# Delta levels: the transposed inverse moves to the other half of the partitions

## The diff under test

The transpose `TJ[:, 1]` and Y are held on the partitions of half 1 - g instead of g. Y's cells now read half g and write half 1 - g. The two updates read different halves and are issued in turns, head by head: the one of the inverse from half 1 - g to half g, and the one of the transpose from half 1 - g to half 1 - g, so that four cells in a row stand on four different quarters of the array. Level 0 makes the transpose by a matmul with the identity instead of taking the masked block itself, which adds 8 cells for each direction and tile. The accumulator layout becomes 256 contiguous columns for each set of cells. The last subtractions read the transpose from the other half.

```diff
-QUADS = ((0, 0), (2, 1), (1, 0), (3, 1), (2, 0), (0, 1), (3, 0), (1, 1))
+QUADS = tuple((h, g) for h in range(4) for g in range(2))
...
+        def inverse_cells(d, k):
+
+            return heads4(ps_all[:, inverse_bank(d) * 512 + 256 * k:inverse_bank(d) * 512 + 256 * k + 256])
+
+        def start_cells(d, k):
+
+            return heads4(ps_all[:, 512 * k + 256 * d:512 * k + 256 * d + 256])
...
+        def heads4(v):
+
+            return v.rearrange("p (h t) -> p h t", h=4)
...
-                def in_cells(b, at, lhsT, rhs):
+                def in_cells(across, lhsT, rhs):
 
                     for h, g in QUADS:
                         r = half(g)
-                        mm = fp32(cell(b, at, h, r), lhsT[r, h, :], rhs(r, h))
+                        mm = fp32(across[half(1 - g), h, :], lhsT[r, h, :], rhs(r, h))
+                    return mm
+
+                def in_four(across, far, along, near):
+
+                    for h in range(4):
+                        for to, out, (lhsT, rhs) in ((1, across, far), (0, along, near)):
+                            for g in range(2):
+                                mm = fp32(out[half(g ^ to), h, :], lhsT(half(g), h), rhs(half(g), h))
                     return mm
...
-                            pe.wait_ge(dv[o]["tt"].sem, dv[o]["tt"].at(l, TT_TILE * (i - 1) + 1))
+                            pe.wait_ge(dv[o]["tt"].sem, dv[o]["tt"].at(l, TT_TILE * (i - 1) + 2))
...
-                        mm = in_cells(0, 128 * d, b["B0"], lambda r, h: idc[r, :])
+                        mm = in_four(start_cells(d, 1), (lambda r, h: idc[r, :], lambda r, h: b["B0"][r, h, :]),
+                                     start_cells(d, 0), (lambda r, h: b["B0"][r, h, :], lambda r, h: idc[r, :]))
...
-                            in_cells(inverse_bank(d), 0, b["B0" if lv % 2 == 0 else "B1"],
+                            in_cells(inverse_cells(d, 0), b["B0" if lv % 2 == 0 else "B1"],
                                      lambda r, h: b["TJ"][r, 0, h, :]).then_inc(e["y"].sem, 1)
...
-                            in_cells(inverse_bank(d), 128, b["TJ"][:, 1], lambda r, h: b["Y"][r, h, :])
-                            in_cells(inverse_bank(d), 256, b["Y"], lambda r, h: b["TJ"][r, 1, h, :]).then_inc(e["p1"].sem, 1)
+                            y, j = (lambda r, h: b["Y"][r, h, :]), (lambda r, h: b["TJ"][r, 1, h, :])
+                            in_four(inverse_cells(d, 1), (j, y), inverse_cells(d, 2), (y, j)).then_inc(e["p1"].sem, 1)
...
-                            act.copy(b["Y"].rearrange("p (k g) t -> p k (g t)", k=2), cells(inverse_bank(d), 0)[:, 0]).then_inc(e["ye"].sem, 1)
+                            act.copy(b["Y"], inverse_cells(d, 0)).then_inc(e["ye"].sem, 1)
...
-                        ve.tensor_tensor(b["TJ"][:, 0].rearrange("p (k g) t -> p k g t", k=2), id4.rearrange("p (k g) t -> p k g t", k=2),
-                                         cells(0, 128 * d)[:, 0].rearrange("p k (g t) -> p k g t", g=2), ALU.subtract).then_inc(e["tt"].sem, 1)
-                        ve.tensor_tensor(b["TJ"][:, 1], id4, b["B0"], ALU.subtract).then_inc(e["tt"].sem, 1)
+                        for j in range(2):
+                            ve.tensor_tensor(b["TJ"][:, j], id4, start_cells(d, j), ALU.subtract).then_inc(e["tt"].sem, 1)
...
-                                tj = b["TJ"].rearrange("p j (k g) t -> p j k (g t)", k=2)
-                                ve.tensor_tensor(tj, tj, cells(z, 128, 2), ALU.subtract).then_inc(e["tt"].sem, 1)
+                                tj = b["TJ"].rearrange("p j h t -> p (j h t)")
+                                ve.tensor_tensor(tj, tj, bank(z, 512, 256), ALU.subtract).then_inc(e["tt"].sem, 1)
...
-                                    r = half(g)
-                                    w = ve.tensor_tensor(b["TF"][r, :, r].rearrange("p (k g) t -> p k g t", k=2),
-                                                         b["TJ"][r, 1].rearrange("p (k g) t -> p k g t", k=2),
-                                                         cells(z, 256)[r, 0].rearrange("p k (g t) -> p k g t", g=2), ALU.subtract)
+                                    r, o = half(g), half(1 - g)
+                                    w = ve.tensor_tensor(b["TF"][r, :, r], b["TJ"][o, 1], inverse_cells(d, 2)[o], ALU.subtract)
```

More of the change, by code:

```diff
@@ L1716, in _ @@
                 id4 = idc.rearrange("p (o n) -> p o n", o=1).to_broadcast([P, 4, CELL])
-                hx = lambda x: x.rearrange("p (k g) t -> p k (g t)", k=2)
                 cg = lambda x: x.rearrange("p (c g) t -> p c g t", c=2)
@@ L1774, in levels @@
                             if lv < LEVELS - 1:
-                                tj = b["TJ"].rearrange("p j (k g) t -> p j k (g t)", k=2)
-                                ve.tensor_tensor(tj, tj, cells(z, 128, 2), ALU.subtract).then_inc(e["tt"].sem, 1)
+                                tj = b["TJ"].rearrange("p j h t -> p (j h t)")
+                                ve.tensor_tensor(tj, tj, bank(z, 512, 256), ALU.subtract).then_inc(e["tt"].sem, 1)
                             else:
-                                ve.tensor_tensor(hx(b["W"][half(d)]), hx(b["TJ"][half(d), 0]), cells(z, 128)[half(d), 0], ALU.subtract).then_inc(e["tt"].sem, 1)
+                                ve.tensor_tensor(b["W"][half(d)], b["TJ"][half(d), 0], inverse_cells(d, 1)[half(d)], ALU.subtract).then_inc(e["tt"].sem, 1)
                                 for g in range(2):
-                                    r = half(g)
-                                    w = ve.tensor_tensor(b["TF"][r, :, r].rearrange("p (k g) t -> p k g t", k=2),
-                                                         b["TJ"][r, 1].rearrange("p (k g) t -> p k g t", k=2),
-                                                         cells(z, 256)[r, 0].rearrange("p k (g t) -> p k g t", g=2), ALU.subtract)
+                                    r, o = half(g), half(1 - g)
+                                    w = ve.tensor_tensor(b["TF"][r, :, r], b["TJ"][o, 1], inverse_cells(d, 2)[o], ALU.subtract)
                                 w.then_inc(e["tt"].sem, 1)
```

## What the kernel has to compute

```python
lmat = jnp.where(strict, jnp.einsum('bhncd,bhnjd->bhncj', kb, k) * decay, 0.0)
eye = jnp.eye(C, dtype=jnp.float32)
t_inv = lax.linalg.triangular_solve(eye + lmat, jnp.broadcast_to(eye, lmat.shape),
                                    left_side=True, lower=True, unit_diagonal=True)
u = t_inv @ vb
w = t_inv @ (kb * jnp.exp(gc)[..., None])
```

## Baseline

| | |
|---|---|
| time, median of 3 runs | 3149.27 us (3149.17 to 3149.55) |
| the profiled execution's own time, its span | 3141.75 us, 3139.9 us |
| PE, PEld busy | 94%, 88% of the span |
| DVE, ACT, POOL busy | 46%, 26%, 8% |
| mean granted TensorE clock | 0.968 of full speed |
| chain of waits: PE, issue, DVE, ACT | 65%, 24%, 4%, 3% |
| the three 64x64 groups of the levels | 1600 matmul instructions each |
| the delta stage in the first layer | from about 870 to 960 us of the span |

### Its profile

How to read it: one execution, slowest core, us unless ns; L and a number is a source line. 1 busy time by engine, 2 the same in 40 slices (tenths; PEclk the granted TensorE clock), 3 DMA queues, 4 the chain that set the end, 5 groups by cost and what they waited for, 6 DMA issues and landing times.

```text
span 3139.9 us, 58506 instructions
## 1 busy us (share of the span) xinstructions
PE 2950.6 (94%) x24907; PEld 2774.0 (88%) x24907; DVE 1439.3 (46%) x2384; ACT 803.8 (26%) x1167; POOL 247.8 (8%) x297
## 2 busy tenths in 40 slices
PE   4999999898899989999999999998988988999999
PEld 3999999896588889999989999998946878999998
DVE  3434334514676444334354444444166755344344
ACT  2211221323422331212223212123234223222222
POOL 3000000100032100000010000000001311000001
PEclk6999999999899999999999999999989999999999
DMA  7253432112000133543421222221210002211221
GB/s 254 94 187 125 156 107 80 54 55 77 4 6 3 66 124 125 169 160 120 160 80 42 80 80 80 78 69 54 64 44 4 5 14 69 81 57 63 80 80 47
DMA packets 164008, 259.02 MB, mean 82 GB/s; under 512 B 12892, under 2 KB 131908, under 8 KB 163488
## 3 DMA queue, kind: packets, MB, share of 16 engines
q1 hardware_dynamic: 142112, 174.83, 17.1%
q0 software_dynamic: 21760, 82.20, 7.7%
HBM read 253.85 MB, written 3.15 MB: 82 GB/s over the span
## 4 chain that ended last, share of the span: by engine, by line
PE 65%; issue 24%; DVE 4%; ACT 3%; POOLq 1%; DMA 1%; DVEq 1%; POOL 0%; ACTq 0%
PE ps L598 49%; PE ps L585 13%; PE ps L621 2%; POOLq L482 1%; DMA PT<-mod_w 1%; ACT pexp L1303 1%; ACT pTs L1312 1%; PE ps L845 0%; DVE dTF L1781 0%; DVE PT L1422 0%; DVEq L1423 0%; DVE dkdec L1763 0%; DVE dvb L1763 0%; DVE dkbg L1763 0%; DVE dTJ L1756 0%
## 5 line engine op out<-in xcount | busy, mean ns | idle before, releaser
L598 PE MATMUL ps<-hh,uh 128*128 128x320 f32 x3744 | 863.9, 312 | 58.7 <-DVE hl L1449 48.6
L598 PE MATMUL ps<-hl,uh 128*128 128x320 f32 x3744 | 857.5, 310 | 0.0
L598 PE MATMUL ps<-hh,ul 128*128 128x320 f32 x3744 | 857.4, 310 | 0.0
L598 PEld LDWEIGHTS ps<-hh,uh 128*128 128x128 f32 x3744 | 629.2, 189 | 79.3 <-issue 68.0
L598 PEld LDWEIGHTS ps<-hl,uh 128*128 128x128 f32 x3744 | 631.0, 189 | 0.0
L598 PEld LDWEIGHTS ps<-hh,ul 128*128 128x128 f32 x3744 | 630.0, 189 | 0.0
L1414 DVE TENSOR_TENSOR ul<-raw,uh 128x1024 fp32r<-128x1024 f32 x322 | 390.8, 1234 | 338.4 <-ACT uh L1110 322.6
L1459 DVE SCALAR_TENSOR_TENSOR xT<-ps,modT,xT 128x128 f32<-128x128 f32 x736 | 371.2, 547 | 290.8 <-PE ps L598 288.8
L1110 ACT CAST uh<-raw 128x1024 fp32r<-128x1024 f32 x322 | 323.7, 1046 | 500.3 <-PE ps L598 375.3
L1480 DVE SCALAR_TENSOR_TENSOR PT<-ps,PT 128x640 f32<-128x640 f32 x88 | 72.6, 824 | 689.2 <-PE ps L598 689.2
L598 PE MATMUL ps<-gh,uh 128*128 (+1 forms) x1408 | 322.9, 310 | 4.3 <-DVE xT L1459 4.3
(11 more groups left out here) (243 smaller groups left out, 2271.0 us busy)
## 6 DMA issues: line engine op xcount, KB each, us to landing
raw<-ffn_w SPq DMA_DIRECT2D x264, 512.0 KB
PT<-mod_w POOLq DMA_DIRECT2D x72, 1024.0 KB, 8.5
raw<-w_in SPq DMA_DIRECT2D x40, 512.0 KB
raw<-w_out SPq DMA_DIRECT2D x8, 768.0 KB
ub<-mixer_tables POOLq DMA_DIRECT2D x2, 2176.0 KB, 8.2
out<-PT SPq DMA_DIRECT2D x5, 512.0 KB, 4.3
PT<-x_sample SPq DMA_DIRECT2D x4, 512.0 KB, 6.6
raw<-w_out SPq DMA_DIRECT2D x16, 128.0 KB
```

The costliest lines, as they stand in the source:

```text
L598: last = pe.matmul(pair(q)[:, lo:hi], wt[:, wk * P:(wk + 1) * P], mv(mk, lo, hi), start=start and i == 0 and p_ == 0, stop=stop and i == n ...
```

## Forecast, written ahead of the run

TensorE was taken to set the pace in the delta levels, VectorE at tile boundaries. Per layer 11.2, 3.4 and 2 to 3 us make 17 us, 34 us in two, less 5 us for the clock: 3120 us, range 3107 to 3152.

## Measured

The edit saved 1.1% of the run time.

The changed kernel takes 3117.13 us (median of 4 runs, 3116.2 to 3118.84) against 3149.41 us of the kernel before in the same comparison (3149.17 to 3156.2): a ratio of 0.9891, 95% interval 0.9876 to 0.9906.

The account below looks back on a forecast made before the run.

Parts of the forecast that it names:

- Four at a time: Updates in the delta levels: if four quarters run together like the modulation rows' column groups, they take half, 0.93 us less a level.
- The rival: Weight loads or issue into two quarters of one row half do not overlap: 29 ns remains, 3157 us; slower given 0.15.
- levels 2 to 4: Levels 2 to 4 of four tiles, where TensorE sets the pace: 12 x 0.93 = 11.2 us less a layer.
- levels 1 and 5: At a tile boundary, where VectorE is the chain, these two levels give together only about 0.5 us.
- the first tile: First tile of a layer: four levels gain, less a short wait for VectorE, 3.4 us.
- The boundary: Between tiles VectorE is the chain; earlier start of the last subtractions gives about 0.5 us, boundaries 2 to 3 us a layer.
- second start subtraction: VectorE's work stays the same, except that one subtraction reads the accumulator instead of the masked block; no gain counted.
- doubled cells: First level's transposing matmuls double to 64 but at half the cost each, so nothing is lost.
- The clock: Longer gaps at the boundaries sometimes drop the clock, about 2 us each time; 5 us taken off the gain.

## Looking back

### Why the prediction was right

The forecast was 3120 us, range 3107 to 3152; 3117.13 us was measured, against 3149.41 us before.

**The main cause.** The change is faster because the matmuls of the two updates now run on four quarters of TensorE's array at once, where two stood idle. A 64x64 matmul instruction of the updates costs 14.5 ns instead of 29 ns, so the 64 of a level take 0.94 us instead of 1.86 from first start to last, and where TensorE is the limit the whole of that arrives: levels 3 and 4 of a middle tile went from 7.08 and 8.60 us to 6.16 and 7.68 us. With the new layout kept, but each level's updates issued first all on one pair of quarters and then all on the other, levels 3 and 4 took 6.90 and 8.42 us, so 0.18 of the 0.92 us was left, and the kernel took 3149.33 us (ratio to the kernel before 0.9995, interval 0.9983 to 1.0007; its trace also loses the clock behind the stage in both layers, so the levels carry the argument). With the pair changed three times a level it was 6.56 and 8.08 us, and 3134.68 us. Each change of pair keeps 0.17 to 0.18 us, in which two pairs work side by side. So the gain follows the overlap, and the layout alone has no part in these levels.

**Four at a time could be read from another stage.** The step went from the modulation rows, 32 instructions of 256 columns on four column groups in 1.93 us, to four quarters of 64x64. It held, though those rows had shown column groups with one long stream each, and not two quarters that share a row half with short streams and a weight load for each. (The 410 ns that the prediction set beside them is the mean of all 1152 such instructions of the trace; those 32 took 379 ns in the median.) The Trainium skill, page TensorEngine Tiling (Array Packing), section Key Properties, says that different tiles can load weights and multiply in parallel; the 14.5 ns agree. The rival, that weight loads or issue into two quarters of one row half do not overlap, so that 29 ns remains and the kernel takes 3157 us, is refuted by the same number.

**What reaches the end.** The prediction said 0.93 us for each of levels 2 to 4, about 0.5 us for levels 1 and 5 together since VectorE is the chain at the boundary between tiles, and 3.4 us for the first tile. Measured were 0.92 us for levels 3 and 4, 0.54 us for levels 1 and 5, and 3.35 us for the first tile of the second layer (4.0 in the first layer, where that tile ran partly at a granted clock of 0.71 before the change). Level 2 was mis-sized: 0.66 us instead of 0.93, from 5.37 to 4.71 us at the full clock, and with the falls of the clock 2.1 and 2.2 us a layer over four tiles instead of 3.7. TensorE is recorded busy through all 4.71 us, so the wait for VectorE that the boundary has is not the reason; the starts inside show two short breaks. About 0.13 us is a pause between the two directions: the first direction's updates are done so soon that the second's wait until 933.19 us for ScalarE's copy of their Y, which ends at 933.14. Another 0.13 us goes in the matmuls on kbg behind them, 1.22 us instead of 1.09; why was not followed.

**The boundary: right size, half a wrong reason.** The 0.5 us was put down to an earlier start of VectorE's last subtractions. That gives 0.20 us, in level 5. The other 0.34 us, in level 1, stayed (5.30 us) when nearly all the overlap of quarters was taken away. It is VectorE's second start subtraction, which the prediction had named and priced at nothing: it now reads the accumulator instead of GpSimd's masked block. At every boundary between tiles VectorE works without a gap up to its update of level 1, 5.38 us before and 5.04 after. Of this the four start subtractions give 0.44 us, as the fourth takes 0.42 us instead of 0.84, and 0.10 goes back in the operation behind them. In the kernel before, the same operation took 0.42 us for the first direction, with GpSimd idle, and 0.84 us for the second, beside a GpSimd operation. No run put this subtraction back alone.

**Level 0.** That its doubled cells cost nothing was right: with them in two sets one behind the other, about 1.4 us instead of 0.95, level 5 with level 0 stays at 5.21 us between middle tiles, and TensorE still waits 0.27 us for VectorE behind them.

**The clock.** The prediction took 5 us off for more falls of the clock in longer waits at the boundaries, about 2 us each. That was the right sign and size, but most of it came elsewhere. In level 2, behind the boundary, the clock fell in 5 of 8 tiles instead of 3, at 1.2 us each (5.89 instead of 4.71). At the end of the stage in the first layer the three waits went from 0.89, 0.90 and 0.52 us to 1.61, 0.91 and 0.52; the granted clock fell to 0.5, the 1.2 GHz level, and the stretch behind, which took 15.1 us before, took 22.0 us. With three idle matmuls in those waits, so that the longest was 0.56 us, it took 14.7 us and the kernel 3110.99 us. So 6 to 7 us of the gain were given back here, and doing more work got them back. The longer wait makes this fall likely and not certain: over the changed kernel and the three kernels with another order of issue, all with a longest wait of 1.47 to 1.61 us, it came in six of eight layer ends, in the changed kernel itself not in the second layer; over the kernel before and the one with idle matmuls, in none of four.

**What stays open.** That 3120 lies so near 3117 is in part luck. By the traces the levels give 30.6 us where the forecast had 34, the stretches behind the last level of each layer take back 5.6 us, and the spans of the two traces differ by 25.5 us; the medians differ by 32.3 us. The kernel before took 3142 to 3158 us over all comparisons, at a mean granted clock from 0.969 down to 0.960, and its traced execution took 3141.75 us at 0.968. The four runs of the changed kernel had 0.964; runs of the kernel before at 0.964 took 3151.5 and 3152.3 us. That fits a gain of about 34 us at the same clock, but where the longer executions of the kernel before lose their clock is in no trace here.

### What to carry to other kernels

Where small matmuls bound a stage, look at which quarter of the array each stands on (the half of the partitions that it reads, the half that it writes) and place operands so that neighbours in the order of issue stand on different ones: it halved the price here, 14.5 ns an instruction instead of 29. Price it level by level, since in a level where TensorE soon waits for another engine less arrives: 0.66 us instead of 0.92 in level 2. And when a bound engine gets faster, look at the waits that grow behind it: work in a TensorE wait that costs nothing can pay through the clock, 6.1 us here.

### What the runs showed of the hardware

- Matmuls do not start strictly in the order of the program. With 32 update instructions on one pair of quarters and then 32 on the other, the first of the second set starts when 26 of the first have; with sets of 16, when 10 have. In both, six that have not started yet, on the busy quarters, are passed by later ones for free quarters. The Trainium skill, page TensorE: Matmul & The Clock Gate, section The mechanism, says that matmuls keep the order of the program in start and end; the starts recorded here do not.
- Cells of both row halves written to one accumulator bank, on different halves of the partitions, cost no more than in two banks in turn: Y's 32 instructions take 1.15 us in both kernels. The Trainium skill, page TensorEngine Tiling (Array Packing), section Gotcha 1: PSUM Pressure, says that different row tiles cannot access the same bank at once; no such cost shows here.
- Three idle matmuls in each layer went with a kernel that is 6.1 us faster. In the first layer the granted clock was 1.0 in the 12 us behind them (1012.7 to 1024.7 us of the span), where the changed kernel without them had 0.5 from 1014 to 1036 us.
- A VectorE subtraction of 128x256 with the masked block as an operand took 0.42 us while GpSimd was idle and 0.84 us beside a GpSimd operation. With the accumulator as that operand it took 0.42 us beside a GpSimd operation too.
